# Two 512-column matmuls, then two 256-column ones, within each contraction step of a split-precision projection

**Profile.** The page is one execution under the profiler, slowest core; times in us unless marked ns, Lnnn a source line. Parts: engine busy times, 40 slices in busy tenths (PEclk is TensorE's granted clock), DMA queues, the critical chain, the costliest instruction groups (busy, mean ns, idle before and its releaser), DMA issues.

```text
span 3001.7 us, 45154 instructions
## 1 busy us (share of the span) xinstructions
PE 2922.9 (97%) x16516; PEld 2534.9 (84%) x16516; DVE 2130.3 (71%) x2372; ACT 1411.3 (47%) x1671; POOL 421.6 (14%) x382
## 2 busy tenths in 40 slices
PE   7999999999999999999999999999999997999997
PEld 6888888888888888888888888888888886888786
DVE  6666656776677677766666667776887786797777
ACT  5666643346654444443443344544444545434453
POOL 1000000203010000000000000116921100980110
PEclk9999999999999999999999999999999998999998
DMA  5545556653456556666565565565554554555453
GB/s 182 165 147 165 161 179 193 203 186 115 126 182 190 184 191 201 189 195 192 170 196 179 187 192 180 181 193 179 168 178 147 166 182 127 172 176 177 134 168 112
DMA packets 516869, 518.39 MB, mean 173 GB/s; under 512 B 17425, under 2 KB 514685, under 8 KB 516733
## 3 DMA queue, kind: packets, MB, share of 16 engines
q1 hardware_dynamic: 512357, 508.32, 54.1%
q0 software_dynamic: 3296, 5.56, 0.7%
q10 hardware_dynamic: 1080, 2.69, 0.3%
HBM read 514.39 MB, written 2.12 MB: 172 GB/s over the span
## 4 chain that ended last, share of the span: by engine, by line
PE 59%; DVE 9%; ACT 3%; issue 2%; DVEq 0%; POOL 0%; ACTq 0%; POOLq 0%
PE PG L1755 38%; PE PG L1757 19%; DVE WL L1065 3%; ACT WH L594 1%; DVE G L1078 1%; DVE MIX L1507 1%; DVE MIX L1394 0%; DVE F L1078 0%; DVE XRES L1606 0%; DVE TT L1618 0%; DVE TT L1235 0%; PE PX L1803 0%; ACT YH L685 0%; ACT L746 0%; DVE MIX L1725 0%
## 5 line engine op out<-in xcount | busy, mean ns | idle before, releaser
L1755 PE MATMUL PG<-XH,WH 128*128 128x512 f32 x4864 | 1733.8, 401 | 32.7 <-DVE XH L1090 23.2
L1065 DVE TENSOR_TENSOR WL<-RAW,WH 128x1024 fp32r<-128x1024 f32 (+1 forms) x944 | 1131.7, 1232 | 451.6 <-ACT WH L594 441.7
L1757 PE MATMUL PG<-XH,WL 128*128 128x256 f32 x4864 | 1364.6, 281 | 0.0
L594 ACT ACTIVATE WH<-RAW 128x1024 fp32r<-128x1024 f32 (+1 forms) x972 | 992.3, 1049 | 781.8 <-PE PG L1757 549.7
L1755 PEld LDWEIGHTS PG<-XH,WH 128*128 128x128 f32 x4864 | 917.5, 189 | 263.2 <-issue 35.0
L1755 PE MATMUL PG<-YH,WH 128*128 128x512 f32 x2848 | 1000.9, 396 | 7.2 <-DVE YH L1090 3.7
L1757 PEld LDWEIGHTS PG<-XH,WL 128*128 128x128 f32 x4864 | 922.1, 190 | 4.6 <-issue 4.1
L1757 PE MATMUL PG<-YH,WL 128*128 128x256 f32 x2848 | 796.4, 280 | 0.0
L1755 PEld LDWEIGHTS PG<-YH,WH 128*128 128x128 f32 x2848 | 534.1, 188 | 135.7 <-issue 9.5
L1757 PEld LDWEIGHTS PG<-YH,WL 128*128 128x128 f32 x2848 | 537.3, 189 | 1.3 <-issue 1.2
L1078 DVE TENSOR_REDUCE G<-PG 128x512 f32<-128x1024 f32 x198 | 241.2, 1218 | 36.7 <-PE PG L1757 36.6
(11 more groups left out here) (261 smaller groups left out, 1499.0 us busy)
## 6 DMA issues: line engine op xcount, KB each, us to landing
RAW<-in_w_in_dram SPq DMA_DIRECT2D x488, 512.0 KB, 4.7
RAW<-in_w_ffn_gu_dram SPq DMA_DIRECT2D x176, 512.0 KB, 4.6
RAW<-in_w_ffn_down_dram SPq DMA_DIRECT2D x88, 512.0 KB, 4.6
RAW<-in_w_out_dram SPq DMA_DIRECT2D x64, 512.0 KB, 4.6
RAW<-in_w_rnn_out_dram SPq DMA_DIRECT2D x40, 512.0 KB, 4.5
RAW<-in_w_attn_out_dram SPq DMA_DIRECT2D x32, 512.0 KB, 4.5
RAW<-in_w_o_dram SPq DMA_DIRECT2D x32, 512.0 KB, 4.7
RAW<-in_w_ple_gate_dram SPq DMA_DIRECT2D x32, 512.0 KB, 4.8
```

The lines of the kernel that those rows point to most:

```text
L594: nc.scalar.activation(WH[:, u % SLOTS, 0:nk, :], RAW[:, u % SLOTS, 0:nk, :], ACT.Copy)\
L1065: V_.tensor_tensor(WL[:, u % SLOTS, 0:nk, :], RAW[:, u % SLOTS, 0:nk, :], WH[:, u % SLOTS, 0:nk, :].bitcast(fp), ALU.subtract).then_inc(s. ...
L1755: mm(PG[:, b, :], WH[:, slot, kk, cs], x, start=grp.opens and n == 0 and kk == 0, stop=False)
L1757: last = mm(PG[:, b, T:2 * T], WL[:, slot, kk, cs], x[:, 0:T], start=False, stop=grp.closes and n == len(units) - 1 and kk == nk - 1)
```

**Old kernel.**

| | before |
|---|---|
| time, median of 3 | 3007.14 us |
| span of the profiled execution | 3001.7 us |
| mean granted TensorE clock | 0.989 |
| TensorE busy | 2922.9 us, 97% |
| weight loads busy | 2534.9 us, 84% |
| VectorE busy | 2130.3 us, 71% |
| ScalarE busy | 1411.3 us, 47% |
| GpSimd busy | 421.6 us, 14% |
| moved by DMA | 518.39 MB, mean 173 GB/s |

**Computes.**

```python
proj = h @ w_in[i]                      # 2048 -> all inputs of the block
y_r = y_r @ w_rnn_out[i]
y_a = o.transpose(0, 2, 1, 3).reshape(B, S, D_ATTN) @ w_attn_out[i]
x = x + mix @ w_o[i]
gu = h @ w_ffn_gu[i]
x = x + (jax.nn.silu(g) * u) @ w_ffn_down[i]
ple_gate = jax.nn.sigmoid(rmsnorm(x, g_ple[i]) @ w_ple_gate[i])
...
proj = x @ w_in                         # in each of the two hybrid layers
```

**Modification.** In each contraction step, the loop over the two output banks is cut in two: first the two matmuls with the high weights (512 columns each), then the two with the low weights (256 columns each). Operands, banks, flags and the signal on the last matmul are as they were.

```diff
                     for kk in range(nk):
                         x = grp.X[:, grp.base + k0 + kk, :]
                         for j in range(2):
-                            b = 2 * par + j
-                            cs = slice(P * j, P * j + P)
-                            mm(PG[:, b, :], WH[:, slot, kk, cs], x, start=grp.opens and n == 0 and kk == 0,
-                               stop=False)
-                            last = mm(PG[:, b, T:2 * T], WL[:, slot, kk, cs], x[:, 0:T], start=False,
-                                      stop=grp.closes and n == len(units) - 1 and kk == nk - 1)
+                            mm(PG[:, 2 * par + j, :], WH[:, slot, kk, P * j:P * j + P], x,
+                               start=grp.opens and n == 0 and kk == 0, stop=False)
+                        for j in range(2):
+                            last = mm(PG[:, 2 * par + j, T:2 * T], WL[:, slot, kk, P * j:P * j + P], x[:, 0:T],
+                                      start=False, stop=grp.closes and n == len(units) - 1 and kk == nk - 1)
                     last.then_inc(s.unit, 1)
```

**Estimate beforehand.** The prediction took TensorE, busy 97% of the span, as the limit. Its 3856 steps at an unchanged pace make 2668 us, and the untouched remaining 339 us bring 3006 us, between 2978 and 3032 us.

**Effect.** About level: a run takes 0.29% less time than it did.

| | before | after |
|---|---|---|
| time, median of 12 | 3006.49 us | 2995.95 us |
| lowest to highest | 2995.34 to 3012.34 us | 2993.87 to 2996.44 us |
| span of the profiled execution | 3001.7 us | 2993.2 us |
| mean granted clock | 0.989 | 0.989 |
| TensorE waiting for VectorE's WL / for its XH | 12.1 / 23.2 us | 13.8 / 23.3 us |

The change makes the kernel 0.29% faster: the ratio is 0.9971, 95% interval 0.996 to 0.9982 (the two medians alone differ by 10.5 us, 0.35%). It does a second thing: the runs before lie 17 us apart, those after 2.6 us.

The account below looks back on a forecast made before the run.

Parts of the forecast that it names:

- The sum of zero: Whole kernel: only the matmul order changes, so nothing is saved or lost; 0 us, 3006 us; chance of same 0.53.
- The step that failed: Contraction steps: a long and a short matmul cost 0.346 us a pair, so 3856 steps take 2668 us.
- the 339 us put down as work that the order does not touch: Outside the contraction steps' matmuls: other work and waits, 339 us, unchanged by the new order.
- In the new order, too, two loads of a step hide behind long matmuls and two behind short ones.: Weight loads of a contraction step: 189 ns each in the record, starting with the matmul before, no visible delay.
- The rival that promised 131 us: Short matmul following a long one into the same bank: 17 ns per pair saved, 2876 us; chance of faster 0.24.
- The rival on the slow side: Two short matmuls in a row: no long one to recover under, 8 ns per step, 3038 us; chance of slower 0.23.

**Why the prediction was right about the size and wrong about the step.**

**The sum of zero.** The prediction was 3006 us, no change, within 2978 to 3032; measured were 2995.95 us against 3006.49 us, a ratio of 0.9971 or 0.29% faster. The range held the time, but the interval of the ratio, 0.996 to 0.9982, excludes no change. The claim that the new order costs the same per step (a step is two long matmuls of 512 columns and two short ones of 256) is wrong. That the sum still came within 0.4% owes much to luck: the paces that it missed differ by 2% only, and the stretch of before that it was read from was the faster kind.

**The main cause.** In the old order TensorE has two paces for the same four matmuls at the same granted clock of 1.00: 693.3 ns (1731 steps of the profiled execution) and 706.7 ns (1868 steps). In the new order it has one, 696.7 ns, in all 3589 undisturbed steps, those with no wait and no other work in them. It is worse than the fast pace and better than the mix of before, 2520.3 us / 3599 = 700.3 ns. Over 3599 steps that is 12.9 us less; TensorE's waits grew by 3.9 us, the profiled spans differ by 8.5 us and the medians by 10.5 us. What removes the slow pace is that lengths no longer alternate. With lengths grouped and a short matmul behind the long one of its own bank, steps again took 696.7 ns and the kernel 2994.4 us, against 3004.45 us for the old order beside it. With lengths in turn and the banks apart, 707 ns came back (1491 steps) and the kernel took 3002.77 us, against 3003.48 us. In the old order with both matmuls made 384 columns long, which leaves out a part of the products, all but 3 steps were fast and the kernel took 2987.6 us, against 3004.45 us.

**The step that failed.** The cost of a long and a short matmul, 0.346 us a pair, was read from one stretch of 2.77 us near 1500 us and used for all 3856 steps, as 2668 us. That stretch is of the fast kind. Near 1717 us the same pair takes 0.353 us, and the mean of before is 0.350 us, by which the steps are 2700 us (an estimate, 3856 x 700.3 ns) and the rest 307 us in place of the 339 us put down as work that the order does not touch. Two stretches, or one count of matmuls over 200 us in several places (693 per 240 us near 1300 us, 567 per 200 us near 1800 us, which is 2.89 and 2.84 per us), would have shown that a step had no one price, and that the new order could win or lose by which pace it got.

**"In the new order, too, two loads of a step hide behind long matmuls and two behind short ones."** The count is right, but it does not fix the cost of a step: with the same count the old order had two paces and the new one a third. Alternating 448 and 320 columns still gave 705.5 ns in 1286 steps, though each load then had at least 320 columns to hide behind. The Trainium skill, "TensorE: Matmul & The Clock Gate", section "LDWEIGHTS (loading the stationary operand)", gives columns / 1.2 ns for a load. By it a load of 128 columns takes an estimated 107 ns, as much as 256 columns take at 2.4 GHz. The trace records 189 ns for one and does not agree; but as the next matmul starts 113 to 120 ns after a load that starts with a short one, the recorded length is not what a load holds up. The run with 320 columns speaks against a tie between load and short matmul as the reason for the slow pace.

**The rival that promised 131 us.** It put 17 ns of each pair on a short matmul that follows a long one into the same bank. With that succession taken away in all but a group's first step, and long and short still in turn, the kernel took 3002.77 us against 3003.48 us; with it restored for one short matmul of each step and the lengths grouped, a step took the change's 696.7 ns. So no such cost is seen. The prediction had rightly held against it that the starts lie two to one, as the columns do.

**The rival on the slow side.** It said that two short matmuls in a row leave nothing to recover under, and put 8 ns per step on it, 31 us (its sum should read 3037, not 3038 us). Against the fast pace the new order does lose, 696.7 against 693.3 ns, 3.4 ns per step, though no run shows that it is for this reason. With four long and four short ones in turn a step cost 701.3 ns and the kernel took 3011.5 us against 3003.48 us. The rival compared the new order with a pace that the old one keeps in half of its steps only, and so got the sign wrong. Both rivals' times, 2876 and 3038 us, lay outside the range that was given.

**What stays open.** No run shows what inside TensorE holds the slow pace, nor what decides it at a restart. In the old order the extra time of the slow pace lies behind the long matmuls (241, 236 and 233 ns in turn, in place of 230); with 448 and 320 columns it lies behind the short ones (149 in place of 143.4 ns), so the two may not have one cause. In a second profile of the unchanged kernel 633 of 3590 steps had changed their pace and 2957 had kept it, so the place in the program weighs but does not decide. That the new order's 696.7 ns lies between the two is measured, not explained.

**What to carry to other kernels.**

A back-to-back stream of matmuls can have more than one steady pace with the same instructions and clock; count matmuls per microsecond in several long stretches before taking one spacing for all. A kernel whose runs scatter by half a per cent (2995 to 3012 us here) while its clock and waits stand still may be drawing among such paces. Reordering by length is then worth a try in small groups: two of a kind gave 0.29% and narrowed the spread from 17 to 2.6 us, four of a kind lost 0.22%, and equal lengths, where the arithmetic allows them, kept the fast pace nearly alone.

**What the runs showed of the hardware that was not expected.**

- Two stable paces for alternating unequal matmuls, 693.3 and 706.7 ns per 1536 columns, at a granted clock of 1.00. The fast one held for up to 398 steps (276 us) without a change, the slow one for up to 302 (213 us). The slow one is a pattern of three pairs, 1060 ns long.
- The pace of one stretch can differ between executions of one program: 238 against 242 short matmuls in 85 us, at 2025 us.
- The 27 ns that a pair of 768 columns takes beyond 320 ns, its columns at 2.4 GHz, are there for every split in the fast pace: 347 ns for 512 and 256, for 448 and 320 and for 384 twice. There 384 columns took 173.4 ns, 448 took 203.3 and 512 took 230, where the columns alone are 160, 187 and 213 ns: between 384 and 512 a column more costs 0.44 ns on average, where 2.4 GHz is 0.417, but the first 64 of them cost 30 ns and the next 64 cost 27. So neither one sum per matmul nor one price per column fits all three. The Trainium skill, "TensorE: Matmul & The Clock Gate", section "Back-to-back issue gap", has N / 2.4 + 2.5 ns for an isolated gap, 216 ns for 512 columns, and about 131 ns for 512 columns in a sustained stream. The 230 ns of this trace, for fp32r matmuls with a new weight tile each, agree with neither, and the measurement decides.
